# Reordering the attention, S5 and gated-unit steps inside a three-mixer layer

**Trace summary.** The page is one execution under the profiler, slowest core; times in us unless marked ns, Lnnn a source line. Parts: engine busy times, 40 slices in busy tenths (PEclk is TensorE's granted clock), DMA queues, the critical chain, the costliest instruction groups (busy, mean ns, idle before and its releaser), DMA issues.

```text
span 958.3 us, 13527 instructions
## 1 busy us (share of the span) xinstructions
PE 945.2 (99%) x5456; PEld 822.5 (86%) x5456; DVE 674.3 (70%) x839; ACT 532.4 (56%) x663; POOL 258.0 (27%) x370
## 2 busy tenths in 40 slices
PE   9999999999899999999999999999999999999997
PEld 8888888899788888888888888888999888888885
DVE  5686688788697665656777866796788976465655
ACT  5644445666884553545556454564869564453552
POOL 5139995010241000000040599931023200000000
PEclk9999999999999999999999999999999999999999
DMA  9855565384245765665477556654843575655641
GB/s 297 291 191 178 194 199 176 114 239 148 93 170 178 236 200 177 190 204 178 142 226 265 189 177 198 196 176 121 234 143 104 179 245 179 200 193 177 197 154 44
DMA packets 133229, 177.01 MB, mean 185 GB/s; under 512 B 4036, under 2 KB 116784, under 8 KB 133168
## 3 DMA queue, kind: packets, MB, share of 16 engines
q1 hardware_dynamic: 130224, 166.84, 54.4%
q0 software_dynamic: 2944, 9.33, 3.0%
HBM read 175.09 MB, written 1.06 MB: 184 GB/s over the span
## 4 chain that ended last, share of the span: by engine, by line
PE 94%; DVE 2%; DMA 2%; ACT 1%; issue 1%; POOL 0%; DVEq 0%
PE bank L1749 30%; PE bank L1752 16%; PE bank L1710 14%; PE bank L1711 14%; PE bank L1712 14%; PE bank L1715 2%; DMA decayed<-forget_sums 1%; PE bank L2014 1%; PE bank L2115 1%; ACT bank L894 1%; DMA forget_sums<-mixbuf 1%; PE bank L2094 1%; PE bank L2103 1%; PE bank L2070 0%; DMA xtok<-in_x 0%
## 5 line engine op out<-in xcount | busy, mean ns | idle before, releaser
L1140 DVE TENSOR_TENSOR wlo<-raw,whi 128x2048 fp32r<-128x2048 f32 (+1 forms) x156 | 359.5, 2311 | 91.3 <-ACT whi L719 90.0
L1749 PE MATMUL bank<-xT,whi 128*128 128x512 f32 x1280 | 319.9, 392 | 0.0
L719 ACT ACTIVATE whi<-raw 128x2048 fp32r<-128x2048 f32 (+1 forms) x156 | 295.8, 1898 | 4.7 <-DMA raw<-in_ffn_w_up 1.8
L1749 PEld LDWEIGHTS bank<-xT,whi 128*128 128x128 f32 x1280 | 232.4, 189 | 43.1
L1752 PEld LDWEIGHTS bank<-xT,wlo 128*128 128x128 f32 x1280 | 174.6, 190 | 12.5
L1752 PE MATMUL bank<-xT,wlo 128*128 128x256 f32 x1280 | 178.5, 282 | 0.0
L1710 PE MATMUL bank<-whi,act_hi 128*128 128x512 f32 x376 | 148.8, 396 | 0.0
L1711 PE MATMUL bank<-wlo,act_hi 128*128 128x512 f32 x376 | 146.8, 390 | 0.0
L1712 PE MATMUL bank<-whi,act_lo 128*128 128x512 f32 x376 | 146.6, 390 | 0.0
L782 ACT ACTIVATE gs<-bank 128x512 f32<-128x512 f32 x40 | 23.9, 598 | 159.0 <-PE bank L1752 159.0
L538 POOL TENSOR_SCALAR xtok<-xn 128x1024 f32<-128x1024 f32 x10 | 15.3, 1529 | 299.9 <-DVE xn L1429 299.9
(11 more groups left out here) (321 smaller groups left out, 1207.5 us busy)
## 6 DMA issues: line engine op xcount, KB each, us to landing
raw<-in_ffn_w_up SPq DMA_DIRECT2D x44, 1024.0 KB, 5.4
raw<-in_ffn_w_down SPq DMA_DIRECT2D x44, 1024.0 KB, 5.0
raw<-in_ffn_w_gate SPq DMA_DIRECT2D x43, 1024.0 KB, 5.4
raw<-in_w_in SPq DMA_DIRECT2D x8, 1024.0 KB, 5.3
raw<-in_w_out SPq DMA_DIRECT2D x8, 1024.0 KB, 5.0
raw<-in_w_in SPq DMA_DIRECT2D x12, 512.0 KB, 5.4
raw<-in_w_in SPq DMA_DIRECT2D x4, 780.0 KB, 4.4
lngb<-in_ln_g POOLq DMA_DIRECT2D x6, 512.0 KB, 4.0
```

The source lines that it names most:

```text
L719: A.activation(body(whi, n), body(raw, n), ACT.Copy).then_inc(hi_done, 1)
L1140: V.tensor_tensor(body(wlo, n), body(raw, n), body(whi, n).bitcast(F32), ALU.subtract).then_inc(lo_done, 1)
L1749: T.matmul(bank[bnk + ft][:, :], hi[:, k, c], xT[:, k, :, :].rearrange("p a n -> p (a n)"), start=k == 0, stop=False)
```

**Old kernel.**

| quantity | value |
|---|---|
| median of three runs | 956.61 us (955.54 to 957.48) |
| profiled execution, its own time | 960.02 us |
| span of the profile | 958.3 us |
| PE busy | 945.2 us (99%) |
| DVE busy | 674.3 us (70%) |
| ACT busy | 532.4 us (56%) |
| POOL busy | 258.0 us (27%) |
| chain that ended last: PE, DVE, DMA, ACT, issue | 94%, 2%, 2%, 1%, 1% |
| in it, the DMA into `decayed` and the one into `forget_sums` | 1% and 1% |
| mean granted clock of PE | 0.997 |

**Task.**

```python
for l in range(DEPTH):                                        # DEPTH = 2, x is 256 x 1024, float32
    x = layer_norm(ALPHA * x + 0.5 * swiglu(x, ffn1...))
    x = layer_norm(ALPHA * x + hybrid_mixer(x, ...))
    x = layer_norm(ALPHA * x + 0.5 * swiglu(x, ffn2...))

def hybrid_mixer(x, ...):
    a_x, a_gate, q, k, v, f_logit, c_u = split(x @ w_in)
    xa = causal_depthwise_conv(a_x, conv_w, conv_b)
    out_a = gelu(a_gate) * rg_lru(xa, ...)
    log_f = log_sigmoid(f_logit + fox_b_f)                    # 6 heads of 64
    out_b = forgetting_attention(q, k, v, log_f)
    out_c = s5_ssm(c_u, ...)                                  # ends in y * sigmoid(y @ w_glu), y = gelu(...)
    return concat(rms_norm(out_a), rms_norm(out_b), rms_norm(out_c)) @ w_out

def forgetting_attention(q, k, v, log_f):
    c = cumsum(log_f)                                         # the forget sums
    logits = q @ k.T * scale + (c[:, None] - c[None, :])      # causal, softmax, then @ v
```

**Change tried.** Eight moves, in the mixer of both layers, all without a change of arithmetic:

- PE makes the forget sums right behind `s5_inputs`, two events earlier; ACT copies them out behind `ahead_mix(4)`.
- POOL fetches the table in two DMAs (heads 0 and 1, then the other four), and masks each part when it is there; the logits of heads 0 and 2 wait for their own part.
- PE turns the S5 outputs behind event 13 instead of ahead of it.
- PE makes the gated unit's product (`glu`) behind the values of heads 0 and 1 instead of ahead of the scores of heads 2 and 3; the square sums of S5 come behind event 16.
- ACT makes the gated unit's sigmoid and `ahead_mix(8)` behind the decays' exponentials, the exponentials of heads 2 and 3 and `query_out(14, 2)`.
- DVE copies the turned S5 outputs (`blocks_out`) and does `ahead_mix(7)` behind the logits of heads 2 and 3, and `ahead_mix(8)` and the gated unit's product behind the scaling of heads 2 and 3.

```diff
 def decays_masked():                                  # POOL
-    pool.dma_start(decayed[:, :, 1:, :]..., sums[L]... .to_broadcast([P, HEADS, SEQ])).then_inc(ly.c_loaded, 16)
-    pool.wait_ge(ly.c_loaded, 16)
-    pool.tensor_tensor(decayed[:, :, 0, :], decayed[:, :, 1, :], causal, ALU.add).then_inc(ly.decay_masked, 1)
-    pool.tensor_tensor(decayed[:, :, 2, :], decayed[:, :, 2, :], causal, ALU.add).then_inc(ly.decay_masked, 1)
+    parts = (slice(0, 2), slice(2, HEADS))
+    for h in parts:
+        pool.dma_start(decayed[:, h, 1:, :]..., sums[L][h]... .to_broadcast([P, h.stop - h.start, SEQ]))\
+            .then_inc(ly.pair_loaded if h.start == 0 else ly.c_loaded, 16)
+    for h in parts:
+        pool.wait_ge(ly.pair_loaded if h.start == 0 else ly.c_loaded, 16)
+        both = causal.to_broadcast([P, h.stop - h.start, P])
+        pool.tensor_tensor(decayed[:, h, 0, :], decayed[:, h, 1, :], both, ALU.add).then_inc(ly.decay_masked, 1)
+        pool.tensor_tensor(decayed[:, h, 2, :], decayed[:, h, 2, :], both, ALU.add).then_inc(ly.decay_masked, 1)
@@ ACT
                 ahead_mix(4)
+                act.wait_ge(c_ready, L + 1)
+                A.activation(crow[0:HEADS, :], bank[4][0:HEADS, 0:SEQ], ACT.Copy, scale=-1.0).then_inc(c_evac, 1)
                 evac(8, ax[:, 2, 3:])
                 conv_tap(2)
                 evac(9, gg[:, 0, :])
-                act.wait_ge(c_ready, L + 1)
-                A.activation(crow[0:HEADS, :], bank[4][0:HEADS, 0:SEQ], ACT.Copy, scale=-1.0).then_inc(c_evac, 1)
                 ahead_mix(5)
...
                 attn_turn(0)
-                ahead_mix(8)
-                act.wait_ge(glu_ready, L + 1)
-                A.activation(gin[:, :, 0:SEQ], bank[2][:, :]..., ACT.Sigmoid).then_inc(glu_sig, 1)
                 attn_turn(1)
                 decays()
                 attn_exp(2)
                 attn_exp(3)
                 query_out(14, 2)
+                ahead_mix(8)
+                act.wait_ge(glu_ready, L + 1)
+                A.activation(gin[:, :, 0:SEQ], bank[2][:, :]..., ACT.Sigmoid).then_inc(glu_sig, 1)
                 key_out(15, 2)
@@ DVE
 def attn_logits(h):
-    if h == 0:
-        vec.wait_ge(ly.decay_masked, 2)
+    if h % 2 == 0 and h < 4:
+        vec.wait_ge(ly.decay_masked, 2 + h)
...
                 attn_logits(1)
-                blocks_out()
                 attn_recip(0)
                 attn_scale(0)
                 attn_recip(1)
                 attn_scale(1)
                 ahead_mix(6)
-                ahead_mix(7)
                 attn_logits(2)
                 attn_logits(3)
-                vec.wait_ge(glu_sig, L + 1)
-                for m in range(2):
-                    V.tensor_tensor(uT[:, m, :], gs[:, m, :], gin[:, m, 0:SEQ], ALU.mult).then_inc(oc_done, 1)
-                ahead_mix(8)
+                blocks_out()
+                ahead_mix(7)
                 attn_recip(2)
                 attn_scale(2)
                 attn_recip(3)
                 attn_scale(3)
+                ahead_mix(8)
+                vec.wait_ge(glu_sig, L + 1)
+                for m in range(2):
+                    V.tensor_tensor(uT[:, m, :], gs[:, m, :], gin[:, m, 0:SEQ], ALU.mult).then_inc(oc_done, 1)
                 rg_mid()
@@ PE
                 s5_inputs()
+                forget_sums()
                 z_event(8)
                 z_event(9)
-                forget_sums()
...
                 scores(0)
                 z_event(12)
+                z_event(13)
                 outputs_back()
-                z_event(13)
                 turn_probs(0)
-                glu()
                 scores(1)
                 turn_probs(1)
                 z_event(14)
                 values(0, 1)
+                glu()
                 z_event(15)
                 turn_probs(2)
-                square_sums(0, 2, 0)
                 scores(2)
                 turn_probs(3)
                 z_event(16)
+                square_sums(0, 2, 0)
                 values(2, 3)
```

More of the change, by code:

```diff
@@ L303, in trunk @@
             "rg_v", "s5_v", "dgd_ready",
-            "f_v", "f_a",             "c_stored", "c_loaded", "decay_masked", "s_ready", "l_done", "nmx_done", "p_done", "rrec_done", "pn_done", "pt_ready", "pt_evac",
+            "f_v", "f_a",             "c_stored", "pair_loaded", "c_loaded", "decay_masked", "s_ready", "l_done", "nmx_done", "p_done", "rrec_done", "pn_done", "pt_ready", "pt_evac",
             "pv_done", "ob_evac", "o_hi", "o_lo", "o_sq", "ss_ready", "gstd_done", "grstd_done", "proj_ready",
@@ L662, in decays_masked @@
                 def decays_masked():
-                    causal = mask[:, :].rearrange("p (o n) -> p o n", o=1).to_broadcast([P, HEADS, P])
+                    causal = mask[:, :].rearrange("p (o n) -> p o n", o=1)
                     pool.wait_ge(c_evac, L + 1)
@@ L667, in decays_masked @@
                     pool.wait_ge(ly.c_stored, 16)
-                    pool.dma_start(decayed[:, :, 1:, :].rearrange("p h a n -> p h (a n)"),
-                                   sums[L].rearrange("(o h) n -> o h n", o=1).to_broadcast([P, HEADS, SEQ]))\
-                        .then_inc(ly.c_loaded, 16)
-                    pool.wait_ge(ly.c_loaded, 16)
[L672 to L675, removed]
+                    parts = (slice(0, 2), slice(2, HEADS))
+                    for h in parts:
+                        pool.dma_start(decayed[:, h, 1:, :].rearrange("p h a n -> p h (a n)"),
+                                       sums[L][h].rearrange("(o h) n -> o h n", o=1)
+                                       .to_broadcast([P, h.stop - h.start, SEQ]))\
+                            .then_inc(ly.pair_loaded if h.start == 0 else ly.c_loaded, 16)
+                    for h in parts:
+                        pool.wait_ge(ly.pair_loaded if h.start == 0 else ly.c_loaded, 16)
+                        both = causal.to_broadcast([P, h.stop - h.start, P])
+                        pool.tensor_tensor(decayed[:, h, 0, :], decayed[:, h, 1, :], both, ALU.add)\
+                            .then_inc(ly.decay_masked, 1)
+                        pool.tensor_tensor(decayed[:, h, 2, :], decayed[:, h, 2, :], both, ALU.add)\
+                            .then_inc(ly.decay_masked, 1)
                 decays_masked()
@@ L1050, in _ @@
                 attn_turn(0)
-                ahead_mix(8)
-                act.wait_ge(glu_ready, L + 1)
-                A.activation(gin[:, :, 0:SEQ], bank[2][:, :].rearrange("p (a n) -> p a n", a=2), ACT.Sigmoid)\
-                    .then_inc(glu_sig, 1)
                 attn_turn(1)
@@ L1059, in _ @@
                 query_out(14, 2)
+                ahead_mix(8)
+                act.wait_ge(glu_ready, L + 1)
+                A.activation(gin[:, :, 0:SEQ], bank[2][:, :].rearrange("p (a n) -> p a n", a=2), ACT.Sigmoid)\
+                    .then_inc(glu_sig, 1)
                 key_out(15, 2)
```

**After the run.** New time over old: 1.0057, so slower.

The kernel after takes 962.54 us (median of five runs, 961.93 to 962.75), the kernel before 956.61 us beside it (955.24 to 957.48): a ratio of 1.0057, with an interval of 1.0045 to 1.0069. It is 5.9 us slower. The time lies outside the range of the prediction and on the other side.

A forecast was written before the change was run, and what follows sets the result against it. PE was taken to bound the kernel nearly everywhere. 4.2 us gained from the late table, less 2.0 us of new waits, plus 0.2 us from fewer product changes, gave 2.4 us gained: 954.2 us, range 952.0 to 956.4.

The forecast's parts named there:

- new waits: PE at the scores of heads 2 to 5, both layers: 2.0 us lost in all.
- fewer changes on PE: Fewer switches between large and small products on PE may give back an estimated 0.2 us.
- head 4's probabilities: PE's wait for them, named only as possibly coming late in the slower outcome: some more than 957.6 us, no size of its own.
- The late table: First layer: head 0's logits wait for the masked table; PE's 2.53 us idle and about 1.7 us of clock go, 4.2 us gained.
- The new wait at the scores of heads 2 and 3: PE reaches these scores at about 247.2, keys come at about 247.8: about 0.7 us of waiting in each layer.
- The scores of heads 4 and 5: On PE they lose the square sums ahead of them: some 0.3 us more in each layer.
- the slower case: New waits lower PE's clock in both layers, 1.7 us each: 957.6 us or some more; slower by over 0.2% had chance 0.10.
- The strongest way to a slower time: PE's granted clock falls behind the new waits in both layers, 1.7 us each: 957.6 us.

**Why the prediction was wrong.**

The forecast was 954.2 us, 2.4 us faster: 4.2 us gained in the first layer, 2.0 us lost in new waits, 0.2 us gained by fewer changes on PE. The change made the kernel 5.9 us slower, 962.54 us against 956.61. The main cause is POOL's early masking, which holds up DVE's steps and so PE's gates: with the masking alone moved behind the convolutions the kernel took 959.24 us, 3.2 to 3.3 us less. Two smaller waits stand beside it: the keys of heads 2 and 3 behind a weight piece (1.8 to 2.1 us back when they go first), and head 4's exponential behind a table load (1.6 to 1.9 us back when the load goes earlier). Together they are about 7 us, about 1 us more than the loss. The three edits were not run together; that they would then leave some 1 us of gain is an estimate from the three differences.

So three steps of the prediction failed: it took a gain of 4.2 us from an execution that was not a usual one, it put the masking's new place at nothing, and it put head 4's probabilities at nothing in its sum.

- **The late table costs 4.2 us in the first layer, and they go.** The waiting was read rightly from its trace (2.53 us idle, then 4.70 us at a granted clock of 0.64), and the size holds for that execution, but it took 960.02 us, 3.4 us above the median of 956.61 that the sum started from. The gap stood in the table of times. Another execution of the same kernel took 955.28 us, 4.7 us less, with no such wait and a clock of 1.00. The sum took off from the median what that one execution had; by the mean clock of the runs, 3 of 39 others may have had it. In the median the early table is worth about 1.2 us. This is an estimate from two distances: 955.28 us lies 1.2 to 1.4 us below the medians of before (956.47 and 956.72 us), and with the new order the kernel took 960.42 us with the table as before and 959.24 us with the early table and its masking out of the way. The early table also goes with a narrower spread: the runs of each of the five kernels that have it lie within 0.7 to 1.2 us, those of the two kernels with the table as before within 3.9 and 4.6 us.
- **Where POOL masks the early table was not asked.** The early table brings the masking some 10 to 14 us ahead, onto DVE's S5 and convolution steps, and the prediction charged nothing for it. In the trace after, two steps of DVE that took 0.69 us each take 1.11 and 1.21 us beside the masking, and the six convolution steps 4.91 instead of 2.96 us. PE then waits 0.93 and 0.31 us at the gates of the first layer, and as much in the second; from the gates' first products to the S5 products behind them it takes 7.31 us instead of 5.54, and everything behind is late. With the early sums and table alone, in the order of before, the kernel took 958.29 us beside 956.47; with the whole change and one wait that keeps the masking behind the convolutions, 959.24 us instead of 962.54. This is the largest of the three, and it is the main cause.

  The chain of waits after shows how the steps are held. Here are its pieces around the masking (start us, us, engine and line):

```profile
229.47 1.11 DVE xn L1537
230.58 1.14 DVE xn L1538
231.72 1.45 DVE xa L1495
...
233.20 1.41 DVE xa L1495
```

  These four steps end at 230.58, 231.72, 233.17 and 234.61, and the four maskings at 230.04, 231.17, 232.88 and 234.31. Each step ends 0.3 to 0.55 us behind one masking, so each seems to have waited for a masking to end and not to have run beside it at a lower rate. That is read from the times of the steps; no run tests it apart. The Trainium skill, "SBUF — State Buffer", section "Who interferes with whom", says that a DVE instruction with two SBUF inputs contends with a GpSimd instruction that reads SBUF, and, under the section's rule of an exclusive lock, that the later of two is blocked until the first is done. The trace agrees in both directions: behind the convolutions it was POOL whose maskings grew, from 1.66 and 1.16 to 2.71 and 2.76 us.
- **The new wait at the scores of heads 2 and 3.** It was forecast at about 0.7 us in each layer, from the table load, the exponentials and the weight piece in ACT's order. It measured 0.53 us in the change as it stands, and 0.77 us with the masking out of the way. Mechanism and size were right. With the masking out of the way and the keys copied ahead of the weight piece, the kernel fell from 959.24 to 957.43 us.
- **The scores of heads 4 and 5.** Forecast at 0.3 us in each layer: from the turning of head 2's probabilities to the values of heads 2 and 3, with the same work between, PE needs 5.63 us after (731.05 to 736.68 in the second layer) and 5.40 before (730.56 to 735.96), so 0.23 us.
- **Fewer changes between large and small products.** They were put at 0.2 us gained. With the keys copied early, so that no wait stands between, PE goes from the scores of heads 0 and 1 to the turning of head 2's probabilities in 17.28 us, and in the second layer of the kernel before in 17.30. Nearly nothing came back.
- **Head 4's probabilities.** They were named only as an addition to the slower case, without a price. The wait is 0.87 us in each layer, and 1.2 us from start to start: from the values of heads 2 and 3 to the turning of head 5's probabilities PE needs 8.10 us after (736.68 to 744.78 in the second layer) and 6.87 in the other execution of before (731.21 to 738.08). The gated unit's sigmoid now stands behind the exponentials of heads 2 and 3, and so the exponential's table is loaded again right in front of head 4's, 1.28 us on an engine that has no idle time from the keys of heads 4 and 5 on. Before, that load stood ahead of the decays, off the path. With the masking out of the way and the table loaded right behind the sigmoid, the kernel fell from 959.24 to 957.63 us. The Trainium skill, "ScalarE: Activation LUTs", section "What ACT_TABLE_LOAD costs", gives about 1283 ns for the load, which agrees, and about 1380 ns more for a drain; here the sigmoid's end and the small exponential's start are 1.3 us apart, so no drain of that size shows in these rows.
- **The strongest way to a slower time**, a lower clock behind the new waits, did not happen: the granted clock is 1.00 in the stretches of 229 to 237 us and of 264 to 270 us after, around the longest new waits (0.93 and 0.87 us). It was slower by waits alone.

What stays open: how often the late table comes in the kernel before, and by how much. Its runs beside the experiments range from 954.50 to 959.09 us, and a trace is there of two executions, one of them with the wait. The mean clock points to a few runs with the whole wait; what spreads the others over more than 3 us isn't shown.

**What to carry to other kernels.**

Before a wait is priced from a profile, hold the profiled execution's own time beside the median of the timed ones: a gap as large as the wait says that the wait may belong to that execution alone. When work moves to an earlier place on an engine that is off the path, look up what the engines on the path do at that place; here POOL's masking, free while DVE was idle, cost 3.2 us beside DVE's steps. The idle time in the list of waits was less than the delay here (1.24 us against 1.77 us at the gates of a layer): take the time from the start of the work ahead of the wait to the start of the work behind it, and hold it against the other kernel's. And a function moved on ACT takes its table load along, and leaves one in front of the next function of another kind; a one-column activation in idle time can take that load.

**What the runs showed of the hardware that was not expected.**

- DVE's steps with two inputs and POOL's masking held each other up: a DVE convolution step of about 0.5 us took 1.45 us beside a masking of 1.75 us, and maskings of 256 columns took up to 2.76 us beside DVE's weight pieces.
- The DMA into the table took about 3 us longer in one execution of a program than in another (issue at 234.54 us and masking from 242.30 us on, against 233.90 and 238.78 us). Behind the 2.53 us that PE then stood idle its granted clock was 0.64 over the next 4.70 us, and in the kernel with the new order and the table as before, where PE stood idle 1.88 us at 247 to 249 us, it was 0.81 between 247 and 256 us. Around the idle times of 0.93 and 0.87 us in the kernel after it was 1.00.
